# Projection and feed-forward matmuls interleaved with attention: every fourth step instead of every second

## The edit

Outside the tail, `make_plan` places no job in a slot whose number is a multiple of four, so that of the even slots every second one is left, with twice the credit. The cap on the credit goes from 9 to 14, the most jobs of one slot from 9 to 14, and a shift of four credits between slots 2 and 4 of each chunk is dropped. The rates and what is computed stay.

```diff
@@ -537,7 +537,7 @@
         first = (cur + queue)[0].kind if cur or queue else None
         rate = rate_g if first == "G" else rate_f if first and first not in ("QA", "QB", "KX", "KY", "VB") else rate_kv
-        credit = min(credit + 2 * rate + {2: 4, 4: -4}.get(s % 64, 0), 9.0) if not full else 8.0
+        credit = min(credit + 2 * rate, 14.0) if not full else 8.0
 
         for it in list(specials):
@@ -552,8 +552,8 @@
             specials.remove(it)
-        for _ in range(9):
-            if credit < 1:
+        for _ in range(14):
+            if credit < 1 or not full and s % 4 == 0:
                 break
```

## The computation

```python
h = rms_norm(x, norm_mix[l])
z = h @ w_in[l]
aq, ak, av, bq, bk, bv, ga, gb = split_cols(z)
...
oa = gqa_attention(aq, ak, av)      # softmax(q k^T / 8) v
ob = diff_attention(bq, bk, bv, lam)  # (softmax_0 - lam * softmax_1) v
ob = rms_norm(ob, subln_b[l]) * (1.0 - lambda_init)
...
y = jax.nn.sigmoid(ga) * (oa @ w_proj_a[l]) + jax.nn.sigmoid(gb) * (ob @ w_proj_b[l])
x = x + y @ w_out[l]
h = rms_norm(x, norm_ffn[l])
x = x + (jax.nn.silu(h @ w_gate_ffn[l]) * (h @ w_up_ffn[l])) @ w_down_ffn[l]
return rms_norm(x, norm_final)
```

## Baseline

| what | value |
|---|---|
| time, median of 3 runs | 3290.06 us (3274.59 to 3293.66) |
| span of the profiled execution, slowest core | 3250.7 us |
| spans of the 8 cores in it | 3227.2 to 3250.7 us |
| TensorE (PE) busy | 2917.1 us, 90% |
| ScalarE (ACT) busy | 2253.4 us, 69% |
| VectorE (DVE) busy | 1776.1 us, 55% |
| chain that ended last | PE 72%, DVE 9%, issue 7%, ACT 6%, DMA 4% |
| granted TensorE clock, mean per core | 0.951 to 0.959 |

### Its profile

One profiled execution on the slowest core, in us unless ns is written; L12 is line 12 of the kernel. 1 busy time (PEld: TensorE's weight loads), 2 busy tenths in 40 slices (PEclk: granted clock), 3 DMA queues, 4 the chain that ended last, 5 costly groups with the idle time before them and its releaser, 6 DMA issues.

```text
span 3250.7 us, 61653 instructions; the slowest of 8 cores (3227.2 to 3250.7 us)
## 1 busy us (share of the span) xinstructions
PE 2917.1 (90%) x19402; PEld 1147.0 (35%) x19402; DVE 1776.1 (55%) x2713; ACT 2253.4 (69%) x2602; POOL 391.2 (12%) x371
## 2 busy tenths in 40 slices
PE   4889888999999999889999889998889997899887
PEld 3672323333333333333333333333333332333333
DVE  5883334332222221046668877777877768775533
ACT  2568887888899999997778666676757765663111
POOL 3351110112322310000000000000000000000000
PEclk8769999999999999999999999999989999999988
DMA  6654232324434333043334433334533335233533
GB/s 185 192 190 122 64 102 69 98 68 109 116 93 124 87 81 75 3 140 94 98 93 131 119 80 110 101 113 132 146 90 110 109 113 170 79 101 101 172 108 123
DMA packets 162329, 358.36 MB, mean 110 GB/s; under 512 B 21728, under 2 KB 56864, under 8 KB 152736
## 3 DMA queue, kind: packets, MB, share of 16 engines
q1 hardware_dynamic: 152880, 308.66, 30.8%
q0 software_dynamic: 9136, 45.74, 7.7%
HBM read 343.16 MB, written 68.30 MB: 127 GB/s over the span
## 4 chain that ended last, share of the span: by engine, by line
PE 72%; DVE 9%; issue 7%; ACT 6%; DMA 4%; DVEq 0%; POOL 0%; ACTq 0%; SPq 0%; POOLq 0%
PE ps L936 29%; PE ps L903 12%; PE ps L902 9%; PE ps L887 8%; PE ps L886 6%; ACT P L985 5%; PE ps L947 2%; DVE acc L1048 2%; PE ps L188 1%; DMA xf<-x_T 1%; PE ps L195 1%; DMA rrn<-r_scr 1%; DVE acc L1165 1%; DMA r_scr<-rp 1%; PE ps L964 0%
## 5 line engine op out<-in xcount | busy, mean ns | idle before, releaser
L985 ACT ACTIVATE P<-ps 128x1024 bf16<-128x1024 f32 x2048 | 1979.8, 1028 | 494.9 <-PE ps L886 331.3
L1048 DVE TENSOR_TENSOR acc<-acc,P 128x512 f32<-128x512 f32 x1008 | 694.9, 689 | 213.5 <-ACT P L985 184.9
L902 PE MATMUL ps<-P,vb 64*128 64x512 bf16 x4096 | 622.6, 385 | 6.3 <-DVE o L1061 6.3
L903 PE MATMUL ps<-P,VA 64*128 64x512 bf16 x4096 | 618.7, 381 | 0.0
L887 PE MATMUL ps<-qc,KA 64*128 64x512 bf16 x2048 | 401.9, 386 | 67.4 <-ACT P L985 51.4
L936 PE MATMUL ps<-yT,W 128*128 128x512 bf16 x1664 | 413.9, 390 | 50.6 <-DVE acc L1165 21.9
L886 PE MATMUL ps<-qc,kb 64*128 64x512 bf16 x2048 | 401.7, 389 | 28.6 <-ACT P L985 22.4
L902 PEld LDWEIGHTS ps<-P,vb 64*128 64x128 bf16 x4096 | 207.8, 96 | 177.4 <-issue 25.1
L903 PEld LDWEIGHTS ps<-P,VA 64*128 64x128 bf16 x4096 | 209.5, 95 | 152.1 <-issue 15.3
L936 PEld LDWEIGHTS ps<-yT,W 128*128 128x128 bf16 x1664 | 147.8, 99 | 304.7 <-issue 169.2
L887 PEld LDWEIGHTS ps<-qc,KA 64*128 64x128 bf16 x2048 | 113.8, 93 | 396.8 <-issue 358.5
(11 more groups left out here) (176 smaller groups left out, 2354.2 us busy)
## 6 DMA issues: line engine op xcount, KB each, us to landing
W<-w_scr SPq DMA_DIRECT2D x352, 256.0 KB, 2.9
kb<-k_scr SPq DMA_DIRECT2D x128, 256.0 KB, 3.2
vb<-v_scr SPq DMA_DIRECT2D x128, 256.0 KB, 3.9
kxf<-x_T SPq DMA_DIRECT2D x14, 2048.0 KB, 11.6
w_scr<-w_all POOLq DMA_DIRECT2D x100, 256.0 KB, 4.4
xf<-x_T SPq DMA_DIRECT2D x16, 1024.0 KB, 10.0
oaT<-x_T SPq DMA_DIRECT2D x16, 1024.0 KB, 10.6
ktb<-tab_b SPq DMA_DIRECT2D x16, 512.0 KB, 4.1
```

The source lines that it names most:

```text
L902: return p.e.matmul(out, lhsT=f.vb[i % 4][r, (kt % 8) * 128:(kt % 8 + 1) * 128], rhs=rhs, start=start, stop=stop)
L903: return p.e.matmul(out, lhsT=g.VA[r, kt, 64 * m:64 * m + 128], rhs=rhs, start=start, stop=stop)
L985: a.e.activation(out=f.P[n % RP][:], in_=g.PS[n % 2][:], func=AF.Exp, scale=0.125).then_inc(f.a_p, 1)
L1048: v.e.tensor_tensor(out=acc[:], in0=acc[:], in1=P[:, 0:512], op=ALU.add).then_inc(f.v_acc, 1)
```

## Timing with the edit

Run time went up by 4.7%.

The changed kernel is slower: the ratio of its time to that of before is 1.0472 (95% interval 1.0398 to 1.0545), which on 3282 us (the median of before with one more run) is 3437 us, 155 us more. Its plain median over four runs is 3518.71 us, because two of them (3601 and 3647 us) were disturbed, one die at a lower clock; the ratio leaves them out. The profiled execution took 3436.62 us. TensorE's granted clock, each core's mean as a share of the higher level of 2.4 GHz, is practically the same in both profiled executions (0.951 to 0.959 before, 0.950 to 0.958 after), so it does not explain the difference.

The account below looks back on a forecast made before the run. Two score banks can't hide the long runs, so late scores and two exponentials set the pace; 100 us lost in the first half and 45 us in the second gave 3430 us, slower, range 3350 to 3500.

Parts of the forecast that it names:

- The main cause: Attention slots: a long run delays the next scores, then two exponentials must end before the next run; chain about 4.65 us.
- The size in the first half: While keys and values are projected: chain 4.65 us against TensorE's 4.0, costing 0.45 us in some 220 groups, 100 us.
- The saved excursions: Projection slots: going in and out of job matmuls costs about 0.2 us; the change saves one such switch per four slots.
- The second half: Runs of about 11 jobs: row sums standing alone cancel the saving; chain adds about 0.2 us in some 240 groups, 45 us.
- Jobs in the tail as neutral: Slots after attention: jobs pushed into the tail cost there what they save earlier; no net time.

## Looking back

### Why the prediction was right, and where it was off

The prediction was 3430 us, slower; the time is about 3437, 155 us more than before. The main cause is the wait for two exponentials after each long run of jobs: with the exponential cut to half its width, the two schedules are 13 us apart instead of 155.

**The main cause, right.** The prediction said that a long run of jobs delays the next scores, and that, with two score banks, two exponentials must then follow before the next run's slot can start. The trace shows this ring: in the projection stage 0.54 us from scores to exponential, 2.09 us for two exponentials and the hand-over, and 2.15 us for scores, values and six jobs, together 4.78 us for four slots against 4.31 before. What shows it to be the cause is the shorter exponential, 512 of the 1024 columns: beside the 13 us in all, in the first 14 of attention's 32 chunks the schedule with jobs in every fourth slot is then 20.9 us faster, where with the full exponential it was 81.4 slower. ScalarE waits for late scores and TensorE for late exponentials in turn, while neither is busy all the time (65% and 86%). The idle time repeats in group after group. By the Trainium skill ("Perfetto Trace Analysis", Optimization Strategy) such consistent bubbles on an engine that should be saturated can mean that SBUF or PSUM has no room for the next tile. The trace agrees as far as it goes: the scores wait for the exponential that reads their bank (0.25 us at 860.19 in the profile of the changed kernel). A third score bank was not tried.

**The size in the first half, right.** It was put at 0.45 us in each of some 220 groups, 100 us. Measured: 0.43 to 0.48 us in a group with five or six jobs, and 81.4 us in all, over 206 runs of which 170 hold five or six jobs. With the new rule in the first half alone the kernel was 83 us slower.

**The saved excursions, real but half as large.** Going from half-array matmuls to full-array ones and back was put at 0.2 us. In the first half 402 slots with such work became 215; with the exponential cut to half, where TensorE sets the pace, that was worth 20.9 us in the first 14 chunks, which is 0.11 us for each slot saved. That is half of what 0.2 us would give: in the group looked at, the run itself has its 0.2 us, but one slot without jobs took 0.75 us instead of 0.65. By the Trainium skill ("TensorEngine Tiling (Array Packing)", Key Properties) a change of tiling mode drains TensorE. The trace of before agrees: two slots with three jobs take 2.16 us, of which 1.31 are scores and values and 0.65 the jobs, so that 0.2 us are left for both sides.

**The second half, too small.** The prediction gave it 45 us, 0.2 us a group, and took jobs pushed to the tail (the slots after attention) as neutral. Measured: 42 to 59 us more in attention's second half (chunks 16 to 31), although 146 jobs had left it, and 27 to 32 us more in the tail, where those jobs went. At 0.215 us each those jobs are 31 us, so that the slots' own loss is 73 to 90 us, 1.6 to 2 times the term. Four slots with 8 jobs take 0.30 us more than before and with 14 jobs 0.47 (medians 5.43 to 5.73 and 6.36 to 6.83 us). Part of it was seen rightly: 187 of 255 row sums stood in a slot with jobs before and 38 do now, and the slots with any such work fell only from 471 to 433, so few switches are saved. The wait for exponentials, which the 45 us stood for, rose by 40 us (28 to 68), so that this part had about the right size. What the step left out is VectorE. After a late burst of exponentials its running sums come late and in a row, the row sums' evacuation stands behind them and behind the end-of-chunk work, and the next run waits for that bank: 61 us of such waits became 111. But 30 us of other waits for VectorE went away at the same time, so VectorE's net part is 20 us. TensorE's idle time grew by 64 us in all (127 to 191); the other 9 to 26 us of the 73 to 90 are not located. The timed runs agree with 20 us, within their spread: with VectorE's sums cut to 64 columns the two schedules are 137 us apart by the mean of the cores' spans, against 154 to 162 with full sums. The Trainium skill ("Perfetto Trace Analysis", Per-engine timelines) calls ScalarE's and VectorE's queues strictly first in, first out, and the rows agree: in the profile of the changed kernel the evacuation at 3025.94 us starts only when the five operations in front of it are done. By the profiled executions, and with the 31 us of the moved jobs added back, the second half's own loss of 73 to 90 us was 26 with the short exponentials and 42 with the short sums. Together the two cuts take more than there is, so both waits stand on one ring and their shares don't add up; the timed runs give the sums the smaller part.

**Jobs in the tail as neutral, wrong in general.** With jobs in every second slot as before, but up to 14 in a slot, 160 jobs moved from the tail into attention's second half. The tail gave back 38.8 us, 0.24 a job, and the second half took 44 to 61 more, 0.28 to 0.38 a job. The kernel was 0.9% slower in all (17 us of it in the first 14 chunks, where only the shift of four credits was gone). So a job does not cost the same in both places. That the longer run makes it dearer is likely, but it was not separated from the dropped shift.

The total came out near the forecast because an estimate 19 us too high in the first half and the 24 to 46 us missed in the second half and the tail partly offset each other. That much of the closeness is luck. Another 5 us lie in the front, which the change does not touch and which varies by 14 to 16 us between cores.

### What to carry to other kernels

When matmuls of another kind fill the gaps of a two-bank pipeline, price the ring, not the engines. Add up the latency from the first matmul after the longest run to its consumer, as many consumer operations as there are banks, the hand-over back, and the run itself. Grouping such matmuls saves the switch (0.2 us in the rows, 0.11 of it got back here) but costs more than that once the run is longer than what the banks can cover. Here, in the projection stage, runs of two or three jobs left TensorE busy for 194 of 200 us, and runs of five or six cost 0.43 to 0.48 us a group. Then look at every in-order queue behind the consumer: an engine that is busy half the time (VectorE, 52%) can still be late with a bank that the next run needs. And add up all waits for an engine, not one kind, before a loss is put down to it: here one kind grew by 50 us while the others shrank by 30.

### What the runs showed of the hardware

The exponentials of 128x1024 overlap at their ends: each takes 1.03 us but two in a row take 1.94 and four 3.77, 0.91 to 0.92 us apart, so that ScalarE's limit for a step is 0.92 and not 1.03. From the start of a score pair to that of its exponential 0.55 us pass in branch A (700.59 to 701.14) and 0.66 in branch B (2605.66 to 2606.32), and from the end of an exponential to the scores that wait for it about 0.14.
